# Mixture of experts by pairs of experts: one pass of 128 tokens with both experts, gate, residual and final norm

## The edit

The unit of work is now a pass of 128 tokens that share both of their experts. The 4 groups have 6 pairs each, so tokens are sorted into 24 lists, and each token stands in one list. There are 87 passes. Each pass holds one weight set per side (x = 0, 1) in three pieces; a piece is reloaded by an index that is beyond the bound, so that nothing is moved, where the expert of that side stays the same. The activations are the stationary operand of gate and up, the 512 columns of a weight piece the moving one. Both experts' down products are accumulated in PSUM, with the token's two weights already in the activations. Gate, residual, final norm (its inverse root on DVE, by three Newton steps) and the indexed store to `out` are part of the pass. The expert weights come in one array already laid out as they are read, and are still cast by DMA into scratch during the mixing. The table has one scatter per block of 128 tokens where it had two. The order of each engine:

```diff
 def moe_pe(e):
+            e.wait_ge(SEM["m_gsel"], 1)
+            xtr(0)
+            for p in range(NPASS + 1):
+                if p < NPASS:
+                    up(p, 0)
+                if p >= 1:
+                    atr(p - 1)
+                if p + 1 < NPASS:
+                    xtr(p + 1)
+                if p < NPASS:
+                    up(p, 1)
+                if p >= 1:
+                    down(p - 1)
...
+            def up(p, x):
...
+                for k in range(8):
+                    i_ = e.matmul(bank(x), lhsT=xT[p % 2][:, k, :], rhs=wg[x][:, k * 512:(k + 1) * 512], start=(k == 0), stop=(k == 7))
+                i_.then_inc(SEM["m_g"], 1)
...
+            def down(p):
...
+                for half in range(2):
+                    if p >= 1:
+                        e.wait_ge(SEM["m_y"], 2 * (p - 1) + half + 1)
+                    for x in range(2):
+                        for m in range(4):
+                            i_ = e.matmul(bank(4 + half), lhsT=aT[p % 2][:, 4 * x + m, :], rhs=wd[x][:, m * 1024 + half * 512:m * 1024 + half * 512 + 512],
+                                          start=(x == 0 and m == 0), stop=(x == 1 and m == 3))
+                    i_.then_inc(SEM["m_dn"], 1)
```

On DVE and POOL:

```diff
 def moe_dve(e):
+            def act_mul(p, x):
...
+                e.scalar_tensor_tensor(out=av[p % 2][x][:], in0=bank(2 + x), scalar=x2g[p % 5][:, D + x:D + x + 1], in1=sg[x][:],
+                                       op0=ALU.mult, op1=ALU.mult).then_inc(SEM["m_av"], 1)
+            def gated(p):
...
+                for half in range(2):
...
+                    e.tensor_tensor(out=tb[:, hs], in0=bank(4 + half), in1=Gg[p % 4][:, hs], op=ALU.mult).then_inc(SEM["m_y"], 1)
...
+                e.tensor_tensor(out=x2g[p % 5][:, 0:D], in0=tb[:], in1=x2g[p % 5][:, 0:D], op=ALU.add).then_inc(SEM["m_z"], 1)
+            def final(p):
...
+                for _ in range(3):
+                    e.scalar_tensor_tensor(out=t, in0=y, scalar=v, in1=y, op0=ALU.mult, op1=ALU.mult).then_inc(chain, 1)
+                    step()
+                    e.tensor_scalar(out=t, in0=t, scalar1=-0.5, scalar2=1.5, op0=ALU.mult, op1=ALU.add).then_inc(chain, 1)
+                    step()
+                    e.tensor_tensor(out=y, in0=y, in1=t, op=ALU.mult).then_inc(chain, 1)
+                    step()
...
+            for p in range(NPASS + 2):
+                if p < NPASS:
+                    act_mul(p, 0)
+                    act_mul(p, 1)
+                if 1 <= p <= NPASS:
+                    gated(p - 1)
+                if p >= 2:
+                    final(p - 2)
 def moe_pool(e):
+            def next_weight(w, x, p):
+                tiles, nm = ((wg, "l_wg"), (wu, "l_wu"), (wd, "l_wd"))[w]
+                e.indirect_dma_start(out=tiles[x][:], out_offset=None, in_=wsc[w], in_offset=bass.IndirectOffsetOnAxis(ap=widx[:, x, p:p + 1], axis=0),
+                                     bounds_check=lim_w, oob_is_err=False).then_inc(SEM[f"{nm}{x}"], 16)
...
+            for p in range(NPASS + 3):
+                for x in range(2):
+                    if p + 1 < NPASS:
+                        e.wait_ge(SEM["m_g"], 2 * p + x + 1)
+                        next_weight(0, x, p + 1)
+                        e.wait_ge(SEM["m_u"], 2 * p + x + 1)
+                        next_weight(1, x, p + 1)
+                    if x == 0 and p + 3 < NPASS:
+                        load_h(p + 3)
+                        load_x2(p + 3)
+                        load_g(p + 3)
+                if p >= 3:
+                    store(p - 3)
+                if 1 <= p < NPASS:
+                    e.wait_ge(SEM["m_dn"], 2 * p)
+                    for x in range(2):
+                        next_weight(2, x, p)
```

More of the change, by code:

```diff
@@ L186, in build_nc @@
         rw = rRt.alloc("rw", [128, 7, NT, 4], F32)
[L187 to L191, removed]
+        rs = rRt.alloc("rs", [128, 16, NT], F32)
+        moh = rRt.alloc("moh", [128, NT, 4, 4], F32)
+        msum = rRt.alloc("msum", [128, NT * 24], BF16)
+        pfx = bst[1][:, 0:NT * 24].rearrange("p (t e) -> p t e", e=24)
+        base = bst[0][:, 0:NT * 24].rearrange("p (t e) -> p t e", e=24)
         cstg = ev[1][:].rearrange("p a c -> p (a c)")
@@ L198, in build_nc @@
         wd = [rB.alloc(f"wd{i}", [128, 4096], BF16) for i in range(2)]
[L199 to L203, removed]
+        hg = [rB.alloc(f"hg{i}", [128, D], BF16) for i in range(4)]
@@ new lines, in build_nc @@
+        xT = [rB.alloc(f"xT{i}", [128, 8, 128], BF16) for i in range(2)]
+        sg = [rB.alloc(f"sg{i}", [128, 512], BF16) for i in range(2)]
+        av = [[rB.alloc(f"av{i}{j}", [128, 512], BF16) for j in range(2)] for i in range(2)]
+        aT = [rB.alloc(f"aT{i}", [128, 8, 128], BF16) for i in range(2)]
+        x2g = [rB.alloc(f"x2g{i}", [128, XW], F32) for i in range(5)]
+        Gg = [rB.alloc(f"Gg{i}", [128, D], F32) for i in range(4)]
+        tb = rB.alloc("tb", [128, D], F32)
+        yo = [rB.alloc(f"yo{i}", [128, D], F32) for i in range(2)]
@@ L212, in build_nc @@
[L212 to L232, removed]
@@ L233, in build_nc @@
-        yo = [rC2.alloc(f"yo_{i}", [128, D], F32) for i in range(2)]
-        junk3 = rC2.alloc("junk3", [128, D], BF16)
+        dab = rB.alloc("dab", [128, 2, NP - 1], F32)
+        chk = rB.alloc("chk", [128, NPASS], F32)
+        t24 = rB.alloc("t24", [128, 8, 24], F32)
+        tq = rB.alloc("tq", [128, 16], F32)
+        nwt = rB.alloc("nwt", [128, 4], F32)
+        rowq = rB.alloc("rowq", [128, 1], I32)
+        gidx = rB.alloc("gidx", [128, NPASS], I32)
+        gsel = rB.alloc("gsel", [128, NPASS], I32)
@@ L1355, in up, with atr @@
                 i_.then_inc(SEM["m_u"], 1)
-            def down(i, s):
-                s2, n = i % 2, i * SUB + s
-                if s == 0:
-                    e.wait_ge(SEM["m_aT"], 4 * (i + 1))
-                    e.wait_ge(SEM[f"l_wd{s2}"], 16 * (i // 2 + 1))
-                for half in range(2):
-                    e.wait_ge(SEM["m_ysv" if half == 0 else "m_ysa"], n)
-                    for m in range(4):
-                        i_ = e.matmul(bank(4 + half), lhsT=aT[s2][:, m, s * 128:(s + 1) * 128],
-                                      rhs=wd[s2][:, m * 1024 + half * 512:m * 1024 + (half + 1) * 512], start=(m == 0), stop=(m == 3))
+            def atr(p):
+                pv = bank(7).bitcast(BF16)
+                e.wait_ge(SEM["m_av"], 2 * p + 2)
+                if p >= 1:
+                    e.wait_ge(SEM["m_aT"], p)
+                for x in range(2):
+                    for m in range(4):
+                        i_ = e.transpose(out=pv[:, (4 * x + m) * 128:(4 * x + m + 1) * 128], in_=av[p % 2][x][:, m * 128:(m + 1) * 128], identity=ident_b[:])
+                i_.then_inc(SEM["m_atr"], 1)
@@ L1455, in tables @@
                 step()
-                e.tensor_copy(out=ce_[:, 0:1], in_=nt_[:, 0:1]).then_inc(chain, 1)
+                e.tensor_reduce(out=tq[:, 0:1], in_=ge_, axis=AX.X, op=ALU.add).then_inc(chain, 1)
                 step()
-                for q in range(1, 16):
-                    e.tensor_tensor(out=ce_[:, q:q + 1], in0=ce_[:, q - 1:q], in1=nt_[:, q:q + 1], op=ALU.add).then_inc(chain, 1)
-                    step()
-                e.tensor_scalar(out=tiv, in0=tix[:], scalar1=ce_[:, 15:16], scalar2=None, op0=ALU.is_lt).then_inc(chain, 1)
+                e.tensor_tensor(out=tm_, in0=ge_, in1=nt_, op=ALU.mult).then_inc(chain, 1)
@@ new lines, in tables @@
+                step()
+                e.tensor_reduce(out=tq[:, 1:2], in_=tm_, axis=AX.X, op=ALU.add).then_inc(chain, 1)
+                step()
+                e.tensor_tensor(out=tq[:, 2:3], in0=pid[:, 0:1], in1=tq[:, 1:2], op=ALU.subtract).then_inc(chain, 1)
+                step()
+                e.scalar_tensor_tensor(out=tq[:, 3:4], in0=tq[:, 0:1], scalar=float(RS // 128), in1=tq[:, 2:3], op0=ALU.mult, op1=ALU.add).then_inc(chain, 1)
+                step()
+                e.tensor_scalar(out=tq[:, 4:5], in0=tq[:, 3:4], scalar1=float(TROW), scalar2=None, op0=ALU.min).then_inc(chain, 1)
@@ new lines, in tables @@
+                step()
+                e.tensor_copy(out=rowq[:], in_=tq[:, 4:5]).then_inc(SEM["m_rowq"], 1)
+                mq = mch.rearrange("p (q n) -> p q n", n=NPASS)
+                for j in range(2):
+                    e.tensor_tensor(out=mq, in0=chk[:].unsqueeze(1).broadcast_to([128, NP - 1, NPASS]),
+                                    in1=ce[:, 0:NP - 1].unsqueeze(2).broadcast_to([128, NP - 1, NPASS]), op=ALU.is_equal).then_inc(chain, 1)
+                    step()
+                    e.tensor_tensor(out=mq, in0=mq, in1=dab[:, j, :].unsqueeze(2).broadcast_to([128, NP - 1, NPASS]), op=ALU.mult).then_inc(chain, 1)
+                    step()
+                    e.tensor_reduce(out=wif[:, j, :], in_=mq.rearrange("p q n -> p n q"), axis=AX.X, op=ALU.add).then_inc(chain, 1)
+                    step()
@@ L1462, in tables @@
```

(80 more changed lines are left out.)

517 lines of the change are left out of this document (219 added, 298 removed).

## The computation

```python
# top-1 group, then top-2 experts inside that group; h: (B, S, 1024)
grp_prob = softmax(h @ w_rg + b_rg);  grp_p, grp_idx = top_k(grp_prob, 1)
in_grp   = (h @ w_re + b_re) of the chosen group          # 4 logits
top_p, top_i = top_k(softmax(in_grp), 2);  top_p /= sum(top_p)
y = 0
for e in range(16):                                       # D_EXPERT = 512
    a = silu(h @ w_gate[e]) * (h @ w_up[e])
    y = y + combine[..., e:e + 1] * (a @ w_down[e])
x = x + gt2 * y                                           # gt2: one row of 1024 per sequence
return rmsnorm(x, g_final)
```

## The kernel as it stood

| | before |
|---|---|
| time, median of 3 runs | 5133.01 us (5094.88 to 5139.57) |
| span of the profiled execution, slowest core (core 1) | 5113.5 us |
| spans of the 8 cores | 5005.3 to 5113.5 us |
| mean granted TensorE clock, die 0 / die 1 | 0.808 / 0.807 |
| TensorE (PE) busy | 3087.1 us (60%) |
| VectorE (DVE) busy | 1883.0 us (37%) |
| ScalarE (ACT) busy | 1843.5 us (36%) |
| GpSimd (POOL) busy | 1485.9 us (29%) |
| moved by DMA | 745.46 MB, 146 GB/s |

### Its profile

How to read it: one execution, slowest core, us unless ns; L and a number is a source line. 1 busy time by engine, 2 the same in 40 slices (tenths; PEclk the granted TensorE clock), 3 DMA queues, 4 the chain that set the end, 5 groups by cost and what they waited for, 6 DMA issues and landing times.

```text
span 5113.5 us, 78385 instructions; the slowest of 8 cores (5005.3 to 5113.5 us)
## 1 busy us (share of the span) xinstructions
PE 3087.1 (60%) x23946; PEld 1756.0 (34%) x23946; DVE 1883.0 (37%) x4010; ACT 1843.5 (36%) x3012; POOL 1485.9 (29%) x1107
## 2 busy tenths in 40 slices
PE   3678656777256777256777356288888888810000
PEld 0244433444133444233444234144444444400000
DVE  0236543554254554244454344122122222234443
ACT  0235553444253444253444233123233333322222
POOL 1212141222241222341221222322222222235555
PEclk7889878898677898677899668599999999965555
DMA  8443733344533444432111043378787788877776
GB/s 165 145 81 56 107 123 87 82 86 87 62 117 86 91 87 89 66 122 73 62 57 50 21 134 114 92 249 257 242 269 279 261 272 271 269 226 228 229 226 209
DMA packets 277543, 745.46 MB, mean 146 GB/s; under 512 B 63392, under 2 KB 113312, under 8 KB 254880
## 3 DMA queue, kind: packets, MB, share of 16 engines
q0 software_dynamic: 113696, 350.46, 27.6%
q1 hardware_dynamic: 163456, 390.00, 24.4%
HBM read 602.84 MB, written 247.63 MB: 166 GB/s over the span
## 4 chain that ended last, share of the span: by engine, by line
PE 40%; issue 15%; DVE 13%; DMA 9%; ACT 9%; POOL 9%; another core or an unknown queue 1%; SPq 1%; DVEq 1%; ACTq 0%; POOLq 0%
PE ps L694 7%; PE ps L1353 5%; PE ps L1345 5%; PE ps L1365 5%; PE ps L769 4%; POOL C_x2t L1611 3%; PE ps L726 3%; ACT A_pT L860 3%; DMA B_wu<-wsc_u,B_eidx 3%; POOL A_h2f L1185 2%; PE ps L785 2%; PE ps L710 2%; PE ps L685 2%; DVE C_y L1547 2%; ACT A_qraw L843 2%
## 5 line engine op out<-in xcount | busy, mean ns | idle before, releaser
L860 ACT ACTIVATE A_pT<-ps 128x1024 bf16<-128x1024 f32 (+3 forms) x768 | 696.0, 915 | 615.3 <-PE ps L710 387.3
L694 PE MATMUL ps<-A_hT,A_wub 128*128 128x512 bf16 x1664 | 438.9, 411 | 180.6 <-DVE A_rt L1054 86.7
L726 PE MATMUL ps<-A_dv,A_pT 128*128 128x129 bf16 x4352 | 391.4, 233 | 104.7 <-issue 60.9
L1353 PE MATMUL ps<-B_hgT,B_wu 128*128 128x384 bf16 x1856 | 367.6, 330 | 105.2 <-issue 88.3
L1521 DVE TENSOR_TENSOR B_aT<-ps,B_sg 128x384 bf16<-128x384 f32 x232 | 129.3, 558 | 796.7 <-PE ps L1353 440.2
L1345 PE MATMUL ps<-B_hgT,B_wg 128*128 128x384 bf16 x1856 | 359.1, 339 | 16.6 <-DMA B_wg<-wsc_g,B_eidx 7.2
L726 PEld LDWEIGHTS ps<-A_dv,A_pT 128*128 128x128 bf16 x4352 | 300.2, 104 | 192.4 <-issue 139.0
L710 PE MATMUL ps<-A_qT,A_kT 64*128 64x128 bf16 x4352 | 252.4, 232 | 142.6 <-issue 85.6
L1365 PE MATMUL ps<-B_wd,B_aT 128*128 128x512 bf16 x1392 | 328.7, 378 | 13.8 <-DVE B_ysb L1528 2.5
L1185 POOL TENSOR_TENSOR A_h2f<-A_h2f,P_B 128x1024 f32<-128x1024 f32 x64 | 152.4, 2381 | 608.8 <-DVE A_h2f L1125 608.8
L1159 POOL TENSOR_TENSOR A_hb<-A_h2f,P_B 128x1024 bf16<-128x1024 f32 x64 | 154.1, 2408 | 533.6 <-DVE A_h2f L1039 533.6
(11 more groups left out here) (179 smaller groups left out, 5263.5 us busy)
## 6 DMA issues: line engine op xcount, KB each, us to landing
ysl<-B_ysb SPq DMA_DIRECT2D x58, 1536.0 KB
A_xs<-x SPq DMA_DIRECT2D x128, 512.0 KB, 4.0
x2d<-A_xs SPq DMA_DIRECT2D x64, 512.0 KB, 2.9
C_x2t<-x2d SPq DMA_DIRECT2D x64, 512.0 KB
out<-C_yo SPq DMA_DIRECT2D x64, 512.0 KB, 3.6
Ada_adst<-w_ada SPq DMA_DIRECT2D x12, 2048.0 KB, 9.2
A_wub<-wsc_in SPq DMA_DIRECT2D x32, 512.0 KB, 4.9
wsc_g<-w_gate POOLq DMA_DIRECT2D x16, 1024.0 KB
```

Source lines behind the costliest of these rows:

```text
L694: i_ = e.matmul(pb, lhsT=w[:, kk, col * 128:(col + 1) * 128], rhs=hT[:, kk, j * 512:(j + 1) * 512], start=(kk == 0), stop=(kk == 7))
L726: i_ = e.matmul(bank(ob)[:, m * 129:(m + 1) * 129], lhsT=pt[:, o0:o0 + 128], rhs=dv[:, x["c0"] + ci, h, :], start=(x["c0"] == 0 and ci == ...
L860: e.activation(out=dst, in_=src, func=AF.Exp, scale=0.125).then_inc(SEM["act_pr"], 1)
L1353: i_ = e.matmul(bank(2 + m % 2)[:, 0:TS], lhsT=wu[s2][:, k * 512 + m * 128:k * 512 + (m + 1) * 128], rhs=hgT[s2][:, k, :], start=(k == 0), ...
```

## On the chip

The kernel now needs 6.7% more time.

The changed kernel takes 5500.91 us (median of 4 runs, 5434.67 to 5529.75), the kernel before 5136.29 us in the same session: a ratio of 1.067, with a 95% interval of 1.055 to 1.079. In two of the four executions of the changed kernel one die ran at a lower clock and took longer than the other; they are in the median, but not in the ratio. It is slower, where 4570 us was forecast.

A forecast was written before the change was run, and what follows sets the result against it. TensorE was taken to bound the expert stage: 1096 us for 87 passes plus 90 us stalls, about 1190 us against 1210 before. Sum: 5133 - 588 (final stage) - 20 (expert stage) + 45 (couplings) makes 4570 us, range 4450 to 4770.

The forecast's parts named there:

- The final stage of 608 us: After the expert stage, without TensorE work: folded into the passes, its 608 us go and an estimated 20 us drain stays.
- The start of the expert stage: Loses some 20 us to larger tables, clears and first weights, and gains as much from 16 fewer scatters.
- A pass costs what its fullest engine costs: Expert stage: TensorE sets the pass at about 12.6 us, 1096 us for 87 passes, with POOL nearly equal at 12.2 us.
- the 13.7 forecast: Forecast us per pass in the expert stage, stalls included; the stage of 87 passes was put at 1190 us.
- strongest way to a time that is not faster: POOL's in-order waits stretch passes to 20.7 us or more, about 5136 us total; chances: within 1% 0.02, slower 0.03.
- 45 us for couplings: Added to the whole kernel's sum for couplings between engines that the forecast could not price.
- 90 us for stalls at changes of the pair: Expert stage: added because weight reloads at pair changes put up to 6 MB into one pass.
- TensorE's clock: Expert stage: granted clock of 0.97 to 0.98 in the kernel before, underlying the matmul times used.
- TensorE's own time: Per pass about 12.6 us: eight 512-column matmuls at 1.89 us, six times, and two transpose sets at 0.61 us each.
- POOL's ten transfers at 12.2 us: Per pass, ten indirect transfers at 0.95 us each plus 0.27 us between them; called the tightest, nearly TensorE's time.

## Afterwards

### Why the prediction was wrong

The forecast was 4570 us, in 4450 to 4770; measured were 5501 us. The main cause: in each pass POOL must issue, in this order, a gather of residual rows for three passes ahead and the next weight reload, and the gather waits for a buffer that VectorE gives back only at the end of its work on the pass. TensorE's next matmuls wait for the reload. TensorE, VectorE, POOL and landing thus follow one another in a round of 24.4 us (8.4 + 7.6 + 3.3 + 5.05) instead of overlapping. With the gathers of residual rows and gate rows issued one pass nearer and nothing else changed, the kernel took 4776 us, 725 us less, POOL's wait fell from 1085 to 2 us, and a pass on core 5, a core of the die that stayed undisturbed, fell from 24.0 to 13.9 us. With five of the six weight reloads of a pass taken out and the round left whole, it still took 5377 us (23.8 us a pass on core 5).

- The final stage of 608 us leaves and a short drain stays: right. The last matmul ends 23 us ahead of the end of the span. The start of the expert stage came out at 3270 us after 3295: near the forecast of no change.
- A pass costs what its fullest engine costs, about 12.6 us of TensorE, with 12.2 us of POOL beside it: this is the step that failed. It compared busy sums of engines, each by itself, and never followed the waits of POOL's program around once. Everything needed stood in the new kernel's program: the residual gather waits until `m_yo`, the count of finished norms, is p-1 when it loads for p+3; VectorE raises `m_yo` to p-1 in its turn p, and only after `gated(p - 1)`, which waits for TensorE's last product of that turn. A pass took 25 us on the slowest core; 11.4 us more than the 13.7 forecast (stalls included), over 87 passes, is 990 us. The forecast named POOL's order as its strongest way to a time that is not faster, from 20.7 us a pass on, but gave all outcomes that are not faster 0.05 together, and didn't price it by walking the round.
- 45 us for couplings and 90 us for stalls at changes of the pair: too small, and for the wrong thing. Only 78 of 516 reloads moved data (with the gathers nearer, 508.06 MB moved with the reloads and 425.94 MB without, at 1.0486 MB each); it is the steady state that waits, not the changes.
- TensorE's clock: the matmul times were taken at 0.97 to 0.98 as before, and 0.77 was granted. It follows from the round: after an idle time of 11.6 us eight matmuls of 512 columns take 3.57 us, where eight take 1.89 us in the middle of a pass. With both gathers nearer it was 0.95 on core 5, and 1.00 with no reloads.
- TensorE's own time was mis-sized the other way. With nothing to wait for a pass takes 11.2 us, not 12.6: 1.89 us is the length of a group of eight up to its last end, and groups start 1.73 us apart.
- POOL's ten transfers at 12.2 us, just below TensorE: mis-sized. An issue takes 1.00 us alone (12.7 us a pass) and, with both gathers nearer, 1.11 us on average beside VectorE's work, 13.8 us with the gaps, well above TensorE's 11.2. So the six reloads a pass cost 2.7 us a pass on core 5 even with the round broken (4464 against 4228 us), and rows of 128 bytes instead of 8 KB gave none of it back. On the slowest core it was 500 us by the medians (4776 against 4275 us); the rest lies on the other die, where the other engines go on late after TensorE's work, and why stays open. That core 5 then comes to 13.9 us a pass, close to the forecast 13.7, is luck: TensorE was put 1.4 us too high and POOL 1.6 us too low. With the round broken the kernel would have come out at 4776 us by the median, just beyond the upper end of the range, and at 4630 us, inside it, in its fastest execution.

On the reading: the Trainium skill, Perfetto Trace Analysis, section Optimization Strategy, says to find the gaps between an engine's slices and then the semaphore and the instruction that end them. That agrees with this case, where the gaps of 11.6 us on TensorE lead in three steps to a wait on POOL. The Trainium skill, same page, section Identifying the Most-Contended Engine, has one find the engine with the highest occupancy, and judge TensorE by MFU and the share of its weight loads, not by its busy matmuls; in the changed kernel's windows the weight loads had 24%, POOL 38%, VectorE 28%, and none of them was the limit.

### What to carry to other kernels

When several engines work in a software pipeline, write down for each in-order queue what each transfer waits for and in which turn of the other engine that is released, and go around once; the sum of that round is the pass if it is larger than the fullest engine. A transfer that is needed soon should not stand behind one that waits for a late release. A lookahead is only worth what the ring is deeper than the lookahead plus the turns by which the buffer is held: here five buffers with loads three ahead lost to the same five with loads two ahead by 725 us. And when one engine issues every indirect transfer, count the skipped ones too: with ten of them a pass POOL was the fullest engine as soon as the round was gone.

### What the runs showed of the hardware

Skipped transfers are not free. All passes but one issue six reloads of 128 rows, and the changed kernel still moved little. The packet line and the HBM line of three kernels with both gathers one pass nearer, in the order reloads with whole rows, with 128 bytes a row, no reload:

```profile
DMA packets 269005, 508.06 MB, mean 107 GB/s; under 512 B 136141, under 2 KB 153293, under 8 KB 251712
...
HBM read 933.48 MB, written 168.76 MB: 232 GB/s over the span
```

```profile
DMA packets 211213, 427.54 MB, mean 89 GB/s; under 512 B 87080, under 2 KB 105480, under 8 KB 203904
...
HBM read 400.87 MB, written 168.76 MB: 118 GB/s over the span
```

```profile
DMA packets 194695, 425.94 MB, mean 101 GB/s; under 512 B 71816, under 2 KB 88968, under 8 KB 187392
...
HBM read 392.42 MB, written 168.76 MB: 132 GB/s over the span
```

With 8 KB rows a reload leaves 144 packets whether it moves data or not ((269005 - 194695) / 516), so a skipped row is still a small packet. With 128-byte rows it leaves 32 (16518 / 516), and the time did not fall. The HBM line must be read with care: between the first and the third kernel it falls by 541.06 MB, which is 516 reloads of 1.0486 MB (128 rows of 8192 bytes), while the moved data fall by 82.12 MB. Here it counts what the instructions name, skipped or not, and is no measure of the traffic.

POOL's issue of a transfer can take almost twice as long beside VectorE, and it depends on which came first. In the timeline of core 5 with both gathers nearer:

```profile
4008.06 1.02 POOL L1596 DMA_INDIRECT B_wd<-wsc_d,B_widx  x1 [0.57 <-issue]
4008.21 1.23 DVE L1533 TENSOR_TENSOR B_x2g<-B_tb,B_x2g 128x1024 f32<-128x1024 f32 x1
...
4012.78 1.28 DVE L1554 SCALAR_TENSOR_TENSOR B_yo<-B_x2g,B_nwt,B_gfin_bc 128x1024 f32<-128x1024 f32 x1 [0.17 <-DVE B_nwt L1550]
4013.16 1.79 POOL L1579 DMA_INDIRECT B_hg<-h2d,B_gidx  x1 [0.27 <-issue]
...
4019.71 1.23 DVE L1533 TENSOR_TENSOR B_x2g<-B_tb,B_x2g 128x1024 f32<-128x1024 f32 x1
4020.26 1.57 POOL L1601 DMA_INDIRECT out<-B_yo,B_gidx  x1 [0.27 <-issue]
```

The gather of 1.79 us takes 1.01 us alone, the store of 1.57 us takes 1.02 us; both were issued while VectorE was in an instruction with two inputs in SBUF (L1554, the last product of the norm, and L1533, the addition of the residual), and the issue at 4008.06, which came first, was not lengthened. The extra time is about what was left of VectorE's instruction: 0.78 us with 0.90 left, and 0.55 us with 0.68 left. From 3400 us to 150 us before the end that core has 646 issues. The 410 that meet neither of these two instructions take 998 ns on average, and none takes over 1.2 us; nor does any of the 107 that began ahead of one. Of the 129 that began inside one, 102 take over 1.2 us (inside L1554 the median is 1.77 us). By the Trainium skill, SBUF — State Buffer, section Who interferes with whom, a VectorE instruction with two SBUF inputs contends with a GpSimd instruction that reads SBUF; these rows agree, as far as an indirect transfer reads its indices from SBUF. The Trainium skill, same page and section, infers that a `tensor_tensor` does not hold up descriptor generation; with both inputs in SBUF, L1533 did (45 of the 65 issues that began inside it took over 1.2 us), and here the measurement decides. Its weight is not small: it lifts the average issue from 1.00 to 1.11 us, and ten of them with their gaps from 12.7 to 13.8 us, where POOL sets the pass (13.9 us). In the changed kernel POOL stands until the norm is done, and on cores 5 and 7 no issue in the passes after 3400 us meets these instructions.

The time from issue to landing depends on whether the reload is skipped. The reload of the second side's gate weights let TensorE go on 5.05 us after its issue in the changed kernel (4221.36 to 4226.41), and 8.5 us after it with five of six reloads gone (4014.25 to 4022.75), each time behind the same two gathers. In the second stretch 128 packets of 8 KB moved (499 packets, 371 of them under 8 KB), in the first none (645, of which 644 under 8 KB, and one of the instruction queue): the first reload was skipped and the second moved its 1 MB. On core 5 of the kernel that keeps one reload of six, the 64 waits without such packets ended at a median of 4.6 us after the issue and the 10 with them at 8.1 us.
